# The norms of a two-layer decoder step: totals taken in 32-column strips, the square root's table loaded at another place, each block's rounded part first, fillers moved

**Profiler page.** How to read it: one execution, slowest core, us unless ns; L and a number is a source line. 1 busy time by engine, 2 the same in 40 slices (tenths; PEclk the granted TensorE clock), 3 DMA queues, 4 the chain that set the end, 5 groups by cost and what they waited for, 6 DMA issues and landing times.

```text
span 2882.8 us, 55242 instructions
## 1 busy us (share of the span) xinstructions
PE 2750.5 (95%) x22444; PEld 2581.4 (90%) x22444; DVE 1479.3 (51%) x3112; ACT 1047.9 (36%) x1889; POOL 369.6 (13%) x427
## 2 busy tenths in 40 slices
PE   6999999999988899999999999999999879999998
PEld 5999999999776799999999999989987759999997
DVE  1322237887868563222462223588878756532234
ACT  4222224555354352222242222345552723422222
POOL 3000001134035110000010000030420540100000
PEclk7999999999998999999999999999999989999999
DMA  6564433322124335445334444241222253323322
GB/s 232 187 216 133 139 104 85 125 67 58 53 78 143 122 109 159 128 126 173 95 117 141 131 132 141 79 153 45 60 59 65 66 157 122 89 84 92 100 69 66
DMA packets 450450, 324.28 MB, mean 112 GB/s; under 512 B 25113, under 2 KB 403345, under 8 KB 449498
## 3 DMA queue, kind: packets, MB, share of 16 engines
q1 hardware_dynamic: 444858, 296.60, 34.1%
q0 software_dynamic: 5408, 25.17, 2.5%
HBM read 310.48 MB, written 11.24 MB: 112 GB/s over the span
## 4 chain that ended last, share of the span: by engine, by line
PE 76%; DVE 13%; DMA 3%; ACT 3%; issue 2%; POOL 2%; SPq 0%; DVEq 0%; ACTq 0%; POOLq 0%
PE PS L1361 75%; DVE lo_over L2062 1%; DVE score L2596 1%; PE PS L1595 1%; POOL kv L3093 1%; DVE best L2595 1%; DVE W L2526 1%; DMA stage<-in_w_branch_attn 1%; DVE score L2586 1%; DVE xT L2153 1%; DMA stage<-in_w_in 1%; DVE counting L2333 1%; DVE tmpn L2151 1%; DMA kv<-in_cache_k,gi 0%; DMA mod_open<-in_mod_w 0%
## 5 line engine op out<-in xcount | busy, mean ns | idle before, releaser
L1361 PE MATMUL PS<-h_hi,w_hi 128*128 128x260 f32 (+1 forms) x4000 | 834.7, 290 | 7.9 <-DVE lo_over L2062 4.0
L1361 PE MATMUL PS<-h_lo,w_hi 128*128 128x260 f32 (+1 forms) x4000 | 809.1, 284 | 0.0
L1361 PEld LDWEIGHTS PS<-h_hi,w_hi 128*128 128x128 f32 (+1 forms) x4000 | 619.2, 190 | 52.1 <-issue 41.3
L1361 PEld LDWEIGHTS PS<-h_lo,w_hi 128*128 128x128 f32 (+1 forms) x4000 | 620.1, 189 | 0.0
L1361 PE MATMUL PS<-h_hi,lo_apart 128*128 128x260 f32 x2816 | 567.5, 283 | 0.0
L2062 DVE TENSOR_TENSOR lo_apart<-stage,w_hi 128x1024 fp32r<-128x1024 f32 (+2 forms) x304 | 317.7, 1084 | 275.2 <-ACT w_hi L910 272.1
L1361 PEld LDWEIGHTS PS<-h_hi,lo_apart 128*128 128x128 f32 x2816 | 434.5, 189 | 0.0
L910 ACT ACTIVATE w_hi<-stage 128x1024 fp32r<-128x1024 f32 (+4 forms) x442 | 393.7, 923 | 35.4 <-DMA stage<-in_w_in 15.4
L2205 DVE TENSOR_TENSOR hidf<-sil,PS 128x520 f32<-128x520 f32 x88 | 61.3, 696 | 617.1 <-PE PS L1361 617.1
L1361 PE MATMUL PS<-hid_lo,w_hi 128*128 128x260 f32 x1408 | 283.8, 283 | 0.0
L1361 PE MATMUL PS<-hid_hi,w_hi 128*128 128x260 f32 x1408 | 283.0, 282 | 0.0
(11 more groups left out here) (438 smaller groups left out, 3721.7 us busy)
## 6 DMA issues: line engine op xcount, KB each, us to landing
stage<-in_ffn_in SPq DMA_DIRECT2D x176, 512.0 KB, 4.8
mod_stage<-in_mod_w SPq DMA_DIRECT2D x128, 512.0 KB, 6.3
stage<-in_w_in SPq DMA_DIRECT2D x72, 512.0 KB, 3.8
stage<-in_ffn_out SPq DMA_DIRECT2D x64, 384.0 KB, 3.8
stage<-in_ffn_out SPq DMA_DIRECT2D x64, 320.0 KB, 3.4
mod_open<-in_mod_w SPq DMA_DIRECT2D x16, 512.0 KB, 9.2
stage<-in_w_out SPq DMA_DIRECT2D x16, 512.0 KB, 3.6
x_hold<-xT SPq DMA_DIRECT2D x2, 2080.0 KB, 7.3
```

The costliest lines, as they stand in the source:

```text
L1361: return nc.tensor.matmul(out, lhsT, rhs, start=start, stop=stop)
```

**Timings so far.**

- median of 3 runs: 2886.61 us
- the profiled execution's own time: 2884.55 us
- its span: 2882.8 us
- TensorE matmul busy: 2750.5 us (95%)
- VectorE, ScalarE, GpSimd busy: 1479.3, 1047.9, 369.6 us
- granted TensorE clock, mean over the span: 0.966
- chain that ended last, by engine: PE 76%, DVE 13%, DMA 3%, ACT 3%, POOL 2%

**Computes.**

```python
def rmsnorm(x, g):
    xf = x * lax.rsqrt(jnp.mean(x * x, axis=-1, keepdims=True) + EPS)   # over D_MODEL = 1024
    return xf * g

def decoder_layer(...):          # 2 layers; 512 prompt tokens and 8 samples, 520 columns in all
    h = modulate(rmsnorm(x, norm_pre[0]), sh0, sc0)
    x = x + 0.5 * gt0 * rmsnorm(swiglu(h, ffn1_in, ffn1_out), norm_post[0])
    h = modulate(rmsnorm(x, norm_pre[1]), sh1, sc1)
    ...                          # u, q, k, v, q_idx, ... = h @ w_in; mixing
    x = x + gt1 * rmsnorm(mixed, norm_post[1])
    h = modulate(rmsnorm(x, norm_pre[2]), sh2, sc2)
    x = x + 0.5 * gt2 * rmsnorm(swiglu(h, ffn2_in, ffn2_out), norm_post[2])
```

**Change tried.** The totals become four products of 32 result rows each, with 32 columns of ones as the held operand and 136 token columns moving, in place of five products with one moving column; so the roots and what is computed from them are 136 columns wide instead of 5. The spread takes a column of the identity as its held operand and the roots as the moving one. Three fillers follow the first half of the squares' total, three its second half, one stands between the two gated totals, two after the spread of r; the nine before the first block become six. A square root of a constant is issued before the last block's squares. ScalarE writes `h_hi` before `hf`. TensorE waits for `h_rounded` for the products of `h_hi` and for `h_lo_ready` for those of `h_lo`, which are issued one block later, and waits for the samples only before the second half of the first block. The remainder of one weight chunk per boundary moves from VectorE to GpSimd. Transposes of the mixing's parameters move from ahead of the `qi` tiles to within them.

```diff
+    STRIP = P + DEC
...
-    std = sb("std", [P, TT + 1])        # r_tok, R_tok, t_tok and ssq alike
+    std, r_tok, R_tok, t_tok = (nc.alloc_sbuf_tensor_at(n, [P, STRIP], FP32, offset=pT_at + q * STRIP * 4)
+                                for q, n in enumerate(("std", "r_tok", "R_tok", "t_tok")))
+    ssq = sb("ssq", [P, STRIP])
...
-                        nc.scalar.activation(hf[:, n % 2, 0:T], sq[:, n % 2, 0:T], ACT.Identity, bias=b, scale=a)
                         nc.scalar.activation(h_hi[:, k, 0:T], sq[:, n % 2, 0:T], ACT.Identity, bias=b, scale=a)\
+                            .then_inc(h_rounded, 1)
+                        nc.scalar.activation(hf[:, n % 2, 0:T], sq[:, n % 2, 0:T], ACT.Identity, bias=b, scale=a)\
                             .then_inc(h_hi_ready, 1)
...
+                def sqrt_ahead():
+                    nc.scalar.activation(scratch1[:], eps[:], ACT.Sqrt)
...
+                        if m == KD - 1:
+                            sqrt_ahead()
...
-                        for t, cols in enumerate(token_tiles):
-                            last = mm(out[:, t:t + 1], part[:, cols], ones[:, 0:1], start=(q == 0 and (t == 0 or len(terms) == 1)),
-                                      stop=(len(terms) == 1 or q == 1 and t == TT))
+                        for t in range(TT):
+                            last = mm(out[32 * t:32 * t + 32, 0:STRIP], ones[:, 0:32], part[:, t * P:t * P + STRIP],
+                                      start=(q == 0), stop=(q == len(terms) - 1))
+                        if q + 1 < len(terms):
+                            kept_running(PS[:, 2, 1, :], 3)
...
                     total(PS[:, 0, 0, :], ssum, (sq[:, 1], 8 * n + 8)).then_inc(sq_added, 1)
+                    kept_running(PS[:, 2, 1, :], 3)
...
                     total(PS[:, 0, 1, :], acc[:, 0])
+                    kept_running(PS[:, 2, 1, :], 1)
...
-                        mm(wide[:, t * P:(t + 1) * P], root[:, t:t + 1].to_broadcast([P, P]), ident[:])
+                        mm(wide[:, t * P:(t + 1) * P], ident[:, 32 * t:32 * t + 1].to_broadcast([P, P]), root[:, 0:P])
...
                     spread_root(2 * n, r_tok, PS[:, 3, 0, :], PS[:, 1, 1, 0:DEC])
+                    kept_running(PS[:, 2, 1, :], 2)
...
-                    pe.wait_ge(lo_done, chunks[-1].number(1))
                     kept_running(PS[:, 1, 0, :], running)
-                    for k in range(KD):
-                        pe.wait_ge(h_lo_ready, h_waits + k + 1)
...
+                    def block(k, parts):
+                        for half in range(2):
+                            if k == 0 and half and parts[0][1] is x_hi:
+                                pe.wait_ge(hs_ready, samples)
+                            for pair, ch in zip(pairs, chunks):
+                                if k == half == 0 and parts[0][1] is x_hi:
+                                    pe.wait_ge(lo_done, ch.number(1))
+                                for w, x in parts:
...
+                    for k in range(KD + 1):
+                        if k < KD:
+                            pe.wait_ge(h_rounded, h_waits + k + 1)
+                            block(k, ((w_hi, x_hi), (None, x_hi)))
+                        if k:
+                            pe.wait_ge(h_lo_ready, h_waits + k)
+                            block(k - 1, ((w_hi, x_lo),))
+                        if k in between:
+                            between[k]()
...
-                    if j is not None:
-                        pe.wait_ge(hs_ready, j + 1)
...
-                parameters_turned()
-                pe.wait_ge(hs_ready, N + 2)
                 evicted('qi')
-                tiles_together((0, 1), [chunk('qi', u) for u in range(2)], (h_hi, h_lo), KD * (N + 1), 6)
+                tiles_together((0, 1), [chunk('qi', u) for u in range(2)], (h_hi, h_lo), KD * (N + 1), 6, N + 2,
+                               {4: parameters_turned})
...
-                split(chunk('qi', 2))          # VectorE; so too chunk 2 of 'f1i0' and 'f2i0'
                 step_and_modulate(N + 1)
+                dve.wait_ge(lo_done, chunk('qi', 2).number(1))
...
+                def low_part(ch):              # GpSimd
+                    pool.wait_ge(hi_done, ch.number(1))
+                    pool.wait_ge(lo_done, ch.number(0))
+                    pool.tensor_tensor(lows(ch)[:, ch.slot, 0:ch.elems], stage[:, ch.slot, 0:ch.elems],
+                                       w_hi[:, ch.slot, 0:ch.elems].bitcast(FP32), ALU.subtract).then_inc(lo_done, 1)
```

More of the change, by code:

```diff
@@ L199, in build @@
     small = sb("small", [P, DEC])
-    std = sb("std", [P, TT + 1])
[L201 to L204, removed]
+    ssq = sb("ssq", [P, STRIP])
     hs = sb("hs", [P, 3, KD, DEC])
     eps = sb("eps", [P, 1])
+    scratch1 = sb("scratch1", [P, 1])
     pages = sb("pages", [P, 2], I32)
@@ L587, in build @@
     x_ready = sem("x_ready")
+    h_rounded = sem("h_rounded")
     hid_hi_ready, hid_lo_ready = sem("hid_hi_ready"), sem("hid_lo_ready")
@@ L637, in build @@
                                gsq_ready, gsq_added, xg_added, rs_ready, r_spread, std_ready, ssq_ready, root_ready, xn_ready,
-                               h_hi_ready, h_lo_ready, hs_ready, x_ready, xs_stepped, hid_hi_ready, hid_lo_ready,
+                               h_hi_ready, h_rounded, h_lo_ready, hs_ready, x_ready, xs_stepped, hid_hi_ready, hid_lo_ready,
                                pages_in, *k_in)}
@@ L963, in y_std @@
                         act.wait_ge(sums_ready, 1)
-                    nc.scalar.activation(std[:], PS[:, 0, 0, 0:TT + 1], ACT.Sqrt, bias=eps[:]).then_inc(std_ready, 1)
+                    nc.scalar.activation(std[:], PS[:, 0, 0, 0:STRIP], ACT.Sqrt, bias=eps[:]).then_inc(std_ready, 1)
                 def x_std(j):
@@ L1414, in tensor @@
                     pair_turned(MOD_PAIRS - 1)
-                token_tiles = [slice(t * P, (t + 1) * P) for t in range(TT)] + [slice(TOK - P, TOK)]
                 def total(out, *terms):
@@ L1444, in spread_root @@
                     for t in range(TT):
-                        mm(wide[:, t * P:(t + 1) * P], root[:, t:t + 1].to_broadcast([P, P]), ident[:])
-                    mm(narrow, root[:, TT:TT + 1].to_broadcast([P, P]), ident[:, P - DEC:P]).then_inc(r_spread, 1)
+                        mm(wide[:, t * P:(t + 1) * P], ident[:, 32 * t:32 * t + 1].to_broadcast([P, P]), root[:, 0:P])
+                    mm(narrow, ident[:, 96:97].to_broadcast([P, P]), root[:, P:STRIP]).then_inc(r_spread, 1)
                 def spread_r(n):
@@ L1449, in spread_r, with tiles_together @@
                     spread_root(2 * n, r_tok, PS[:, 3, 0, :], PS[:, 1, 1, 0:DEC])
+                    kept_running(PS[:, 2, 1, :], 2)
                 def spread_R(j):
                     spread_root(2 * j + 1, R_tok, PS[:, 3, 1, :], PS[:, 2, 0, 0:DEC])
-                def tiles_together(pairs, chunks, rhs, h_waits, running=9):
+                def tiles_together(pairs, chunks, rhs, h_waits, running=9, samples=None, between={}):
                     x_hi, x_lo = rhs
-                    pe.wait_ge(lo_done, chunks[-1].number(1))
@@ L1458, in tiles_together @@
                     kept_running(PS[:, 1, 0, :], running)
-                    for k in range(KD):
-                        pe.wait_ge(h_lo_ready, h_waits + k + 1)
-                        for pair, ch in zip(pairs, chunks):
-                            for w, x in ((w_hi, x_hi), (w_hi, x_lo), (lows(ch), x_hi)):
-                                for half in range(2):
+                    def block(k, parts):
[6 more added lines that the diff above has]
+                                for w, x in parts:
+                                    w = w or lows(ch)
@@ L1464, in tiles_together @@
                                     last = mm(PS[:, pair, half, 0:HALF], w[:, ch.slot, k * P:(k + 1) * P],
                                               x[:, k, half * HALF:(half + 1) * HALF],
-                                              start=(k == 0 and w is w_hi and x is x_hi), stop=(k == KD - 1 and w is not w_hi))
-                            if k == KD - 1:
-                                last.then_inc(chunk_used, 1)
+                                              start=(k == 0 and w is w_hi and x is x_hi), stop=(k == KD - 1 and x is x_lo))
@@ new lines, in block @@
+                                if k == KD - 1 and half and x is x_lo:
+                                    last.then_inc(chunk_used, 1)
+                    for k in range(KD + 1):
[7 more added lines that the diff above has]
+                            between[k]()
@@ L1517, in body @@
                         if h_waits is not None:
-                            tiles_together((0, 1, 2), [chunk(phase, q, i, 4) for q in range(3)], (h_hi, h_lo), h_waits)
+                            tiles_together((0, 1, 2), [chunk(phase, q, i, 4) for q in range(3)], (h_hi, h_lo), h_waits, 6, h_waits // KD + 1)
                         for m in range(2):
```

(14 more changed lines are left out.)

**Effect.** The edit saved 0.85% of the run time.

| | before | after |
|---|---|---|
| median, 7 runs each | 2877.46 us (2870.18 to 2890.49) | 2856.05 us (2849.63 to 2860.23) |
| ratio to the kernel before | | 0.9915, 95% interval 0.9899 to 0.9930 |
| span of the profiled execution | 2882.8 us | 2854.7 us |
| matmul busy | 2750.5 us | 2716.4 us |
| VectorE, GpSimd busy | 1479.3, 369.6 us | 1488.7, 381.0 us |

The account below looks back on a forecast made before the run. TensorE was taken to bound the kernel between boundaries and right after one. Gains of 6.2 us at three feed-forward boundaries (18.6), 4 us before the mixing and 3 us at first and last norms sum to 25.6: 2861 us, range 2849 to 2874.

Parts of the forecast that it names:

- the start of the blocks: First products after R at each feed-forward boundary: 6.7 us of waiting and fillers become 2.0 us, 4.7 us less.
- the fillers are hidden: Before the first block at feed-forward boundaries: the fillers no longer add to the 2.0 us before TensorE's first products.
- The samples, put at 0.5 us: TensorE's wait for the samples in the first block after a feed-forward boundary: still costs some 0.5 us.
- The gated totals, put at 1.8 us from 3.76: At a feed-forward boundary: 16 passes of about 130 columns, 0.11 us each, take 1.8 us instead of 3.76.
- The wider root arithmetic, put at 0.9 us: On the way to R: six operations on wider roots cost about 0.14 us more each, 0.9 us against the gain.
- The forecast's rival: Clock stays 0.50 through totals, fillers cost 0.43 us, GpSimd delays samples: 2897 us; slower by over 0.5%, chance 0.04.
- R 1.5 us sooner: At a feed-forward boundary: R arrives about 1.5 us sooner, after savings in totals and spread less fillers and wider arithmetic.
- the spread of R: TensorE's spread of R at a feed-forward boundary: it halves, 1.1 us less.
- That fillers and strips hold the clock: In totals and spreads at the boundaries: passes priced at clock 1.00, where the spread had run at 0.50.
- The other boundaries, 4 and 3 us: The two boundaries before the mixing give 4 us together; the first and last norms give 3 us.

**Why the prediction came out right in the time, and where a step of it missed.**

The main cause of the gain is that TensorE's first products after a norm start sooner: at the three feed-forward boundaries 5.51 us instead of 19.64 lie between VectorE's first product with R and TensorE's first product of h, 14.1 of some 24.5 us. With that part alone undone the kernel took 2871.2 us, a ratio to the kernel before of 0.9964 (0.9950 to 0.9978) against 0.9915 (0.9899 to 0.9930) for the whole change. The other way round, with the totals, the spread and the new fillers put back as before and the start kept, it took 2858.88 us, a ratio of 0.9927 (0.9903 to 0.9951).

- **That the start of the blocks bounds a boundary, and 4.7 us fall there each time.** Right: 14.1 us over three is 4.7 each. TensorE used to wait 2.86 us for the samples and then ran nine fillers, which at a clock of 0.53 to 0.57 took 3.88 us; the remainder of the first block, h_lo, had been written at 1481.22 us and was first used after 1483.96. Two parts make it. With only the order of the products undone (both parts wait for h_lo, fillers early) the start took 3.85 us each time, so using the rounded part first gives 2.0 us and moving fillers and waits 2.7 us. That the fillers are hidden held at one boundary of the three: after the mixing stages the six ran at a clock of 0.50, took 2.15 and 2.46 us instead of 1.64, and the first product came 1.81 and 2.11 us after R instead of 1.59. The samples, put at 0.5 us, held TensorE up by about 0.2 us (at its pace of 0.12 us a product it would have gone on at 1466.99 us, and it did at 1467.20), and that was hidden, since TensorE next waited for the second block. The forecast took all of the 4.7 us as gained; up to the next squares' total 1.0 us of it was given back after this boundary, and 0.2 us after each of the others.
- **The gated totals, put at 1.8 us from 3.76.** This step missed: priced as 16 passes one after another, at 0.11 us each. They took 0.44 us for eight, 1.25 us for both with the filler between. A single one of these passes takes 0.29 us from start to end, as the row below shows (count, then shortest, median and longest in ns), so the eighth ends 0.15 us after the first, 0.02 us a pass. The spread's ten passes of at most 128 columns, which write all 128 result rows, took 1.28 us at the same clock of 1.00: the strips overlap. The Trainium skill, "TensorE: Matmul & The Clock Gate", Part 3 on packing small matmuls, says that products whose results lie in different groups of 32 partitions run concurrently in the array; by that rule the trace agrees, with its 0.44 us for eight.

```profile
L1371 PE MATMUL PS<-acc_ffn,ones x48: 279/291/303, 473.6 to 1872.7; 128*32 128x136 f32 x48
```

- **The wider root arithmetic, put at 0.9 us.** This step missed on the other side, and for two reasons. The reciprocal was priced like a multiply: it took 0.19 us for 5 columns and 1.00 us for 136 (6.2 ns a column), where a two-operand multiply went from 0.16 to 0.30 us (1.1 ns a column). And the third of the four operations on t_tok, whose two inputs both lie in SBUF, took 1.05 to 1.17 us at all five boundaries instead of 0.30, each time while GpSimd made the weight remainder (2.36 us from 1458.86 at the second layer's first boundary). The two operations before it read one input from PSUM and took 0.30 us beside the same GpSimd instruction; the fourth, again with both inputs in SBUF, ran after GpSimd had ended and took 0.30 us. The Trainium skill, "SBUF — State Buffer", section "SBUF: two separate sides", says that a VectorE operation with two SBUF inputs and a GpSimd operation that reads SBUF exclude each other for a whole instruction; the trace agrees: VectorE's ended at 1461.38 us, GpSimd's at 1461.22. No run took the GpSimd part away, but where GpSimd ended sooner (the kernel without the new fillers) the operation took 0.90 us and again ended 0.16 us after it, and of the same operation with 5 columns, 0.17 us long where GpSimd was done before it, one that met GpSimd took 0.85 us. So GpSimd's weight remainder costs 0.7 to 0.9 us on the way to R. The forecast's rival had it hold up the samples, which waited for ScalarE's r instead.
- **R 1.5 us sooner.** That the sum came near this is luck, since the two misses cancelled in part: 1.34 us at the boundary forecast for, 5.7 us over five, 1.1 on average; at the boundary after the first layer's mixing R came 0.6 us later than before. At the boundary forecast for, the gated totals and their fillers, up to the start of the spread of r, took 2.44 us less (3.62 to 1.18), from there to the spread of R it was 1.78 us more (2.13 to 3.91), and the spread of R took 0.82 us less, not 1.1 (2.15 to 1.33). The forecast added up terms of TensorE and of VectorE as one chain, and left out that TensorE's spread of r had stood on the way before and no longer does. The chain of waits of the changed kernel at that boundary shows what has become of the way (start, length, engine, what it wrote):

```profile
1460.21 1.18 DVE t_tok L2166
...
1462.19 1.02 DVE R_tok L2169
...
1463.25 1.29 PE PS L1371 x10
```

  TensorE is idle for 2.06 us while VectorE and ScalarE work, and at both boundaries after the mixing the clock fell to 0.50 around the start of the spread of R, which took 2.30 and 2.07 us instead of 1.28. The idle time before it was 1.71 to 2.06 us at all five boundaries, and at the other three the spread took 1.28, 1.28 and 1.47 us; what decides this is not shown. The stretches of the changed kernel at the boundary after the first layer's mixing (length; busy time of PE, PEld, DVE, ACT and POOL; then the granted clock):

```profile
1041.00:1042.00 1.00, 0.00 (x0) 0.00 (x0) 0.49 (x3) 0.47 (x2) 0.07 (x1) 1.00 0.34 83
1042.00:1043.00 1.00, 0.12 (x1) 0.12 (x1) 1.00 (x2) 0.00 (x0) 0.84 (x3) 0.86 0.71 182
1043.00:1044.00 1.00, 1.00 (x5) 1.00 (x6) 0.96 (x2) 0.00 (x0) 0.03 (x1) 0.50 1.05 312
```

- **That fillers and strips hold the clock.** The rival, that strips count as little work and all fillers cost 0.43 us, did not come: the granted clock was 1.00 through the totals at all five boundaries, and with the fillers taken out at four of them (at the one after the first layer's mixing it fell to 0.63 and 0.50). But the fillers themselves gave nothing (2855.37 us without them, ratio 0.9913 with 0.9884 to 0.9941), and with one-column totals between them the same fillers did harm: 2870.97 us, a ratio of 0.9978 (0.9962 to 0.9994), against 2858.88 us and 0.9927 (0.9903 to 0.9951) with neither strips nor fillers.
- **The other boundaries, 4 and 3 us.** Before the mixing, the first product of h starts 2.5 us sooner after R, and the stage's first eviction only 0.35 us, since TensorE waits for VectorE's blocks there; with R sooner by 1.9 and 0.9 us that is 3.5 us for two. The first and last norms gave 2.9 and 1.3 us.

An expectation fell too. I had put undoing the strips at a loss of 0 to 2 us per boundary and 1 to 2 more if the clock fell, a ratio of 0.992 to 0.995; the way to R was 3.3 us longer on average and the ratio 0.9978, because I priced the totals and the roots and not the fillers left standing between one-column products. Undoing the fillers as well showed it: the way to R went from 56.5 to 47.5 us over five boundaries.

**What to carry to other kernels.**

Look first at what stands between the last producer and the first product of the bounding engine: fillers and waits for small operands that are issued behind a wait cost their full length (here 2.7 us of the start at each feed-forward boundary), and the same ones issued ahead of it cost little: nothing at a clock of 1.00, 0.2 and 0.5 us where it had fallen to 0.50. An operation moved to an idle engine can still lie on the way, if it holds up a short one of the engine that it was taken from. Where an operand comes in two parts, let the first part's products go as soon as it is written. A part of a change judged by undoing it alone can be charged with harm that another part does only in its absence: undo both before adding up.

**What the runs showed of the hardware that was not expected.**

- Four products of 32 result rows in different partition groups, eight passes of 136 columns, took 0.44 us at clock 1.00, with 0.29 us for one pass alone; ten passes of a one-column total took 1.25.
- The clock fell with TensorE busy all the time: with one-column totals and three fillers of 512 columns between them it was busy for 2.00 us of 2.00, and the granted clock was 0.66 in that stretch and 0.50 after it, from 1.00 before. So it went at four of five boundaries; at the fifth the clock stayed at 1.00 through the totals.
- VectorE's reciprocal costs 6.2 ns a column, about six times a multiply.
- One VectorE operation of 136 columns with both inputs in SBUF took 1.05 to 1.17 us instead of 0.30 beside a GpSimd subtraction of 1024 columns, and one of 5 columns 0.85 instead of 0.17; each ended 0.02 to 0.17 us after GpSimd's. Beside the same subtraction, operations with one input in PSUM kept their length.
